# Early products over the whole of D, and copies of the states on ScalarE, in an eight-core hybrid mixer block

## The chip, the cores and the metric

The kernel runs on the 8 cores of one Trainium2 chip. Each core has one of the 8 batch elements and does the same work on it; no core talks to another. A time is the device time of one execution, taken on the slowest core. The profile is of one execution, and its page shows the slowest core.

## What is computed

One layer: a norm with a modulation made from a condition vector, two recurrent mixers side by side, a gated merge, an output projection, a second norm and a SwiGLU network, and a last norm. Cut to what matters:

```python
mod = (silu(c) @ w_ada + b_ada)[:, None, :]
sh1, sc1, gt1, sh2, sc2, gt2 = jnp.split(mod, 6, axis=-1)
h = rmsnorm(x, norm1_w) * (1.0 + sc1) + sh1
# hybrid_mixer
proj = h @ w_in
(qa, fa, ia, ga, qb, kb, vb, gb, gk_low, ma, mb) = jnp.split(proj, points, axis=-1)
f = lower_bound + (1.0 - lower_bound) * sigmoid(fa)
o_a = recurrence(silu(qa), 1.0 - f, ia, log(f))          # 8 heads, 128 x 128
gk = log_sigmoid(gk_low @ w_gk2 + b_gk2) / 16
o_b = recurrence(qb * 128 ** -0.5, kb, vb, gk)            # 4 heads, 128 x 256
# recurrence, chunk by chunk: S = exp(b_last) * S + k_dec^T v ; o = q exp(b) S + (masked scores) v
merged = sigmoid(ma) * (y_a @ w_up_a) + sigmoid(mb) * (y_b @ w_up_b)
x = x + gt1 * (merged @ w_o)
h = rmsnorm(x, norm2_w) * (1.0 + sc2) + sh2
x = x + gt2 * ((silu(gate) * up) @ w_ffn_out)              # gate, up = split(h @ w_ffn_in)
```

x has 2048 tokens of D = 2048 for each batch element.

## The kernel before

All activations are held transposed: 128 of the D features on the partitions, tokens along the row. D is thus 16 chunks (`kc`, 0 to 15), and a product of a block of 128 output columns over D is 16 matmuls of 128x128 weights against 512 tokens, for each of two halves (`hf`) of a stage. There are two stages (`s`) of 1024 tokens; the states of the recurrences are carried from the first to the second in `pers`.

Each engine has its own program, written out in its order (`pool_program`, `sp_program`, `pe_program`, `act_program`, `vec_program`), and they meet only at counters: `mm` counts TensorE's steps, `act` ScalarE's, `vec` VectorE's, and one counter for each weight buffer counts transfers. `Slots` keeps for each ring of buffers whose step frees the buffer. GpSimd's program issues nearly all weight loads (they turn f32 in HBM into bf16 in SBUF), in the order in which they are written; a wait in it holds back every load behind it.

**Prologue (stage 0 only).** x comes in 16 chunks; its squares are summed; the modulation's first two parts come as columns: `adc(n)`, 32 weight tiles of 512 KB (`w_ada_c`) in 8 buffers, each 16 matmuls with one output column on TensorE. Two of them (scale and shift of a chunk) free chunk kc: VectorE makes the scale, ScalarE writes `hT[kc]`. TensorE's loop over kc takes two `adc` products, then one matmul for each of four sums of head 0 (`first_products`: f and q of both halves), then the *early products* of that step. These are parts of the input projection for ten blocks that heads need later: `EARLY` names them as (head, block): block 24 is the output gate of head 0, 9 to 13 are f of heads 1 to 5, 36 to 39 are k of heads 8 to 11. `early(n)` makes product n over a piece of D, `early_part` on VectorE moves it from PSUM into an f32 tile `part` or adds it there. The piece n is loaded by `first_half(n)` into one of 8 buffers of 2 KB a partition, behind `adc(n)` of `EARLY_LOADS`. In the kernel before there are two pieces a block, chunks 0 to 7 (steps 8 to 12) and 8 to 12 (steps 13 to 15), and the last three chunks of each block are done in the heads: the weights for them come as tiles of 384 columns (`late` in `pool_program` and in `front`), and VectorE adds the sum to the part (`late` in `vec_program`).

**Heads.** Twelve heads follow, 0 to 7 of the first kind, 8 to 11 of the second. For head n TensorE makes q, the gate g and the next head's f or k from `hT` (16 matmuls a half, unless part of it is there), the transposed keys (`turn`), the scores, the chunks' key-value products (`kv`), the outputs of the head before (`out`) and the sums of its norm (`norm`). In heads 0, 2, 8 and 10 (0, 4, 8, 10 in stage 1) a group of values for several heads is made (`v_group`, L808, 128 matmuls). ScalarE makes tanh or silu, Ln, the exponentials, the copy of the turned keys (`copy_B5`), squares and roots. VectorE makes the running sums (`scan`), keys, queries, masks, results, and in stage 0 the rest of the modulation (`ada`, L1614), for which GpSimd loads a tile each.

VectorE also carries the states: `chain(s, n, hf)` goes through the chunks, each step `S = ebl * S + kv` in f32 (L1601, 128x128 or 128x256), written into a ring of three tiles `S` that hold 4 (or 2) states each. Behind each full group it copies the tile to bf16 (`states`, L1766, 128x512), from where `out` on TensorE reads it (L882). A head has 4 such groups, so there are 96 in the kernel. The wait of `out` is at L876. The waits of scores and norm are at L841 and L893.

Behind the heads come the merge, the projection and the network, in products of pairs of blocks with seven instead of eight block products (`seven`, L637); the change touches nothing of them but ScalarE's copies for head 11, which stand ahead of its squares in the first merge step.

## Time and profile before

| | |
|---|---|
| time, median of 3 runs | 3517.57 us (3517.5 to 3518.18) |
| profiled execution | 3524.57 us, span of its slowest core 3523.5 us |
| spans of the 8 cores | 3510.3 to 3523.5 us, granted clock 0.987 to 0.989 |
| TensorE (PE) busy | 3421.6 us, 97% |
| VectorE (DVE) busy | 2205.9 us, 63% |
| ScalarE (ACT) busy | 997.2 us, 28% |
| prologue, to the first value group | about 200 us |
| heads of stage 0, of stage 1 | about 200 to 600 us, about 1830 to 2275 us |

PE is TensorE, DVE VectorE, ACT ScalarE, POOL GpSimd. Lines are those of the kernel's file. A busy TensorE is one with a matmul in flight, at whatever clock: a matmul of 512 tokens is given with 379 ns from start to end, but the next one starts 216 ns behind it at the full clock of 2.4 GHz, 427 ns at 1.2 GHz. The granted clock is given as a share of 2.4 GHz. A timeline row holds several instructions of one line in a row, with the idle time of the engine ahead of it and what ended that.

### The profile page before, as it was taken

The numbers are of one execution on the slowest core, as the hardware profiler recorded it, in microseconds if no ns is written. First come the engines' busy times: TensorE is split into PE (matmuls) and PEld (weight loads), VectorE is DVE, ScalarE is ACT, GpSimd is POOL, SyncE is SP. The second block draws the span as 40 slices with busy tenths as digits, with TensorE's granted clock in tenths as the row PEclk, the third lists the DMA queues.
The fourth block names the chain that finished last, engine by engine and source line by source line (L and its number), as shares of the span: only waits on it lengthen the run. The fifth ranks groups of instructions, "written<-read, shape, count | busy, mean of one in ns | idle before, by whom it ended". The sixth has DMA issues, their size and how long they took to land.

```text
span 3523.5 us, 48968 instructions; the slowest of 8 cores (3510.3 to 3523.5 us)
## 1 busy us (share of the span) xinstructions
PE 3421.6 (97%) x17356; PEld 1593.1 (45%) x17356; DVE 2205.9 (63%) x3884; ACT 997.2 (28%) x1606; POOL 275.4 (8%) x523
## 2 busy tenths in 40 slices
PE   6789999999999999999999999999999999999998
PEld 2344444444444444444444444444444444444446
DVE  1368887786766756757477564454476575664746
ACT  3134543111242121120264443311124202111016
POOL 1111011111000000000010000000000000000000
PEclk8799999999999999999999999999999999999999
DMA  9965476996946554555487334354393454454553
GB/s 193 146 99 94 81 125 104 151 162 109 197 77 118 100 113 93 109 109 95 72 184 166 68 55 72 63 96 90 61 193 74 82 88 90 80 93 84 96 94 112
DMA packets 106961, 377.46 MB, mean 107 GB/s; under 512 B 11233, under 2 KB 28641, under 8 KB 90337
## 3 DMA queue, kind: packets, MB, share of 16 engines
q0 software_dynamic: 74736, 314.97, 52.3%
q1 hardware_dynamic: 31986, 59.36, 5.9%
q8 instruction: 144, 2.36, 0.3%
q14 instruction: 95, 0.78, 0.1%
HBM read 672.44 MB, written 16.78 MB: 196 GB/s over the span
## 4 chain that ended last, share of the span: by engine, by line
PE 82%; DMA 6%; DVE 6%; ACT 3%; issue 2%; SPq 0%; DVEq 0%; POOL 0%; ACTq 0%; POOLq 0%
PE PS L637 53%; PE PS L625 23%; PE PS L808 4%; DVE SB L1601 3%; DMA SB<-w_ada_c 3%; DMA SB<-xT 2%; DVE SB L1595 1%; DMA SB<-w_ada_l 1%; DVE SB L1614 1%; ACT L1263 0%; ACT SB L1257 0%; ACT SB L1196 0%; DVE SB L1697 0%; PE PS L893 0%; PE PS L1160 0%
## 5 line engine op out<-in xcount | busy, mean ns | idle before, releaser
L637 PE MATMUL PS<-SB 128*128 128x512 bf16 x8624 | 1867.9, 379 | 1.1 <-DVE SB L1595 1.1
L637 PEld LDWEIGHTS PS<-SB 128*128 128x128 bf16 x8624 | 842.8, 98 | 1021.1 <-issue 23.7
L625 PE MATMUL PS<-SB 128*128 128x512 bf16 (+2 forms) x5440 | 1164.5, 371 | 7.5 <-ACT SB L1489 3.4
L625 PEld LDWEIGHTS PS<-SB 128*128 128x128 bf16 x5440 | 519.7, 98 | 595.5 <-issue 23.7
L1595 DVE TENSOR_TENSOR SB<-PS,SB 128x512 f32<-128x512 f32 (+2 forms) x512 | 344.4, 675 | 652.0 <-PE PS L637 533.4
L1595 DVE TENSOR_TENSOR SB<-SB 128x512 bf16<-128x512 f32 (+6 forms) x772 | 448.5, 602 | 87.2 <-ACT SB L1430 20.3
L1598 DVE TENSOR_TENSOR SB<-SB 128x512 bf16<-128x512 bf16 (+3 forms) x901 | 461.5, 544 | 18.1 <-PE PS L637 5.5
L1601 DVE SCALAR_TENSOR_TENSOR SB<-PS,SB 128x512 f32<-128x512 f32 (+3 forms) x512 | 360.8, 713 | 160.6 <-PE PS L637 88.0
L1380 ACT ACTIVATE PS<-PS 128x512 f32<-128x512 f32 x166 | 96.6, 582 | 880.9 <-PE PS L637 880.9
L1601 DVE SCALAR_TENSOR_TENSOR SB<-SB,PS 128x128 f32<-128x128 f32 (+3 forms) x452 | 208.9, 464 | 199.4 <-PE PS L625 111.5
L808 PE MATMUL PS<-SB 128*128 128x512 bf16 x1024 | 225.2, 379 | 1.9 <-DMA SB<-w_v_l 1.8
L1614 DVE SCALAR_TENSOR_TENSOR SB<-SB 128x2048 bf16<-128x2048 bf16 x64 | 146.3, 2286 | 19.4 <-DMA SB<-w_ada_l 19.4
L808 PEld LDWEIGHTS PS<-SB 128*128 128x128 bf16 x1024 | 99.2, 98 | 120.2 <-issue 3.8
L1520 ACT ACTIVATE SB<-SB 128x512 f32<-128x512 f32 x82 | 51.6, 630 | 304.7 <-DVE SB L1595 304.6
L358 POOL DMA_DIRECT2D SB<-w_fi_l x86 | 45.4, 528 | 995.1 <-PE PS L637 795.7
L1385 ACT ACTIVATE SB<-PS 128x512 f32<-128x512 f32 x118 | 70.4, 597 | 134.7 <-PE PS L637 134.7
L1601 DVE SCALAR_TENSOR_TENSOR SB<-SB 128x512 bf16<-128x512 f32 (+1 forms) x112 | 78.5, 729 | 21.7 <-ACT SB L1257 16.3
L1524 ACT ACTIVATE SB<-PS 128x512 f32<-128x512 f32 x82 | 48.8, 596 | 145.2 <-PE PS L637 145.2
L1850 DVE CAST SB<-PS 128x512 bf16<-128x512 f32 x64 | 43.4, 687 | 52.2 <-PE PS L808 52.2
L348 POOL DMA_DIRECT2D SB<-w_in_l x78 | 42.0, 540 | 415.6 <-PE PS L808 116.9
L1430 ACT ACTIVATE SB<-SB 128x512 f32<-128x512 f32 x64 | 39.2, 628 | 124.5 <-DVE SB L1601 119.2
L1395 ACT ACTIVATE SB<-PS 128x512 f32<-128x512 f32 x72 | 43.0, 597 | 97.9 <-PE PS L637 67.7
(117 smaller groups left out, 1535.4 us busy)
## 6 DMA issues: line engine op xcount, KB each, us to landing
SB<-w_fi_l POOLq DMA_DIRECT2D x88, 1024.0 KB, 8.1
SB<-w_fp_l POOLq DMA_DIRECT2D x48, 768.0 KB, 7.0
SB<-w_in_l POOLq DMA_DIRECT2D x70, 512.0 KB, 7.4
SB<-xT SPq DMA_DIRECT2D x64, 512.0 KB, 14.8
SB<-w_ada_l POOLq DMA_DIRECT2D x64, 512.0 KB, 8.8
SB<-w_m_l POOLq DMA_DIRECT2D x32, 1024.0 KB, 9.6
SB<-w_ada_c POOLq DMA_DIRECT2D x32, 512.0 KB, 23.2
SB<-w_v_l POOLq DMA_DIRECT2D x32, 512.0 KB, 6.2
```

The lines of the kernel that those rows point to most:

```text
L358: e.dma_start(out=k.w2[i // 2][:, 0:n], in_=src).then_inc(*k.wl[i](name))
L625: ins = e.matmul(p, w[i], rhs[i], start=(i == 0), stop=(i == n - 1))
L637: ins = e.matmul(p, w[:, i * 128:i * 128 + 128], rhs[i], start=(first and i == 0), stop=(i == n - 1), skip_group_check=not first)
L808: ins = e.matmul(p, k.hT[c][:, tb * 128:tb * 128 + 128], ws[c // 4][:, (c % 4) * 512:(c % 4) * 512 + 512], start=(c == 0), stop=(c == 15))
L1380: e.activation(out=bank[f"{tag}.b"], in_=bank[f"{tag}.a"], func=AF.Copy).then_inc(*act(f"{tag}.ab"))
L1385: e.activation(out=ring_t[f"{tag}.t"], in_=bank[f"{tag}.c"], func=AF.Copy).then_inc(*act(f"{tag}.t"))
L1520: e.activation(out=k.r_t[f"{tag}.u"], in_=k.r_t[f"{tag}.u"], func=AF.Silu).then_inc(*act(f"{tag}.g1"))
L1524: e.activation(out=k.r_t[name], in_=bank[f"{tag}.a"], func=AF.Silu).then_inc(*act(name))
L1595: e.tensor_tensor(out=out, in0=a, in1=b, op=op).then_inc(*vec(name))
L1598: e.tensor_tensor(out=out, in0=a, in1=b, op=ALU.subtract).then_inc(*vec(name))
L1601: e.scalar_tensor_tensor(out=out, in0=a, scalar=s, in1=b, op0=op0, op1=op1).then_inc(*vec(name))
L1614: e.scalar_tensor_tensor(out=t, in0=t, scalar=1.0, in1=k.cond, op0=ALU.mult, op1=ALU.mult, accum_out=col(k.modr, m)).then_inc(*vec(f"mu{n} ...
```

## The change

- `E2, FULL = 16, 10`: all ten blocks are done over all of D ahead of the heads. `CUTS` cuts D into four stages of four chunks, so there are 40 pieces of 128 KB (before: 10 of 256 KB and 10 of 160 KB).
- `PIECES_AT` gives the step kc at which TensorE makes a piece: steps 3 to 14 take three, three, two, one, three, three, three, two, three, three, two, two of stages 0 to 2, in order, and all ten pieces of stage 3 stand behind step 15. A piece of step kc is loaded behind `adc(2 * kc + 3)`, those of stage 3 behind everything else of the prologue.
- The pieces lie in 12 buffers of 1280 bytes a partition in the slots 3, 5, 4, 2 of the weight ring (8 of 2 KB before); a load waits for the product twelve pieces ahead. Three loads of the ring and `ada(0)` wait for products of stage 3.
- No weights are loaded for the ten blocks in the heads, TensorE leaves their products out (`is_full` in `front`), VectorE the adds, and ScalarE and VectorE read `part`.
- VectorE adds each piece of stages 1 to 3 to the part: 20 copies and 60 adds, before 20 and 20, and 20 more in the heads.
- The 96 copies of states are made by ScalarE (`state`, an `activation` with Copy). Its order in heads 1 to 8: copies 0 and 1 of the head before, Ln of the first half, squares, copy 2, Ln of the second half, copy 3, exponentials, squares, both roots. In heads 9 to 11: Ln, Ln, copies 0 and 1, squares, exponentials, copies 2 and 3, squares, roots. Before, in heads 1 to 7, the first root stood ahead of the exponentials.
- `out` waits for ScalarE's copy, and a chain step that begins a tile of `S` waits for the copy of the group three back.

```diff
-E1, E2 = 8, 13
+E2, FULL = 16, 10
...
-EARLY_LOADS = {15: (0, 1), 17: (2, 3), 19: (4, 5), 21: (6, 7), 23: (8, 9), 25: (10, 11), 27: (12, 13), 29: (14, 15, 16), 31: (17, 18, 19)}
-EARLY_AT = {8: (0, 1), 9: (2, 3), 10: (4, 5), 11: (6, 7), 12: (8, 9), 13: (10, 11), 14: (12, 13), 15: range(14, 20)}
+CUTS = (0, 4, 8, 12, 16)
+PIECES_AT = {3: "0.0 0.1 0.2", 4: "0.3 0.4 0.5", 5: "0.6 0.7", 6: "0.8", 7: "0.9 1.0 1.1", 8: "1.2 1.3 1.4", 9: "1.5 1.6 1.7",
+             10: "1.8 1.9", 11: "2.0 2.1 2.2", 12: "2.3 2.4 2.5", 13: "2.6 2.7", 14: "2.8 2.9", 15: "3.0 3.1 3.2 3.3 3.4 3.5 3.6 3.7 3.8 3.9"}
...
+def is_full(s, c):
+
+    return s == 0 and PART.get(c, FULL) < FULL
...
 def early_buffer(k, n):
 
-    return k.sb(k.WOF + 8 * KB + 2 * KB * (6, 7, 2, 3, 4, 5, 0, 1)[n % 8], 1024, BF16)
+    return k.sb(k.WOF + 4 * KB * (3, 5, 4, 2)[n % 12 // 3] + 1280 * (n % 3), 640, BF16)
...
         if n == 0:
-            po.wait_ge(*k.mm.at("early.1.7"))
+            po.wait_ge(*k.mm.at("early.3.9"))
...
-    def first_half(n):
-        st_, i = n // 10, n % 10
-        k0, k1 = ((0, E1), (E1, E2))[st_]
-        if n >= 8:
-            po.wait_ge(*k.mm.at(f"early.{(n - 8) // 10}.{(n - 8) % 10}"))
+    def piece(n):
+        k0, k1 = chunks_of(PIECES[n])
+        if n >= 12:
+            po.wait_ge(*k.mm.at("early.%d.%d" % PIECES[n - 12]))
...
-        for i in EARLY_LOADS.get(n, ()):
-            first_half(i)
-    for i, n in ((4, 3), (2, 5), (3, 9)):
-        k.w1.use(f"early{i}", i, (k.mm, f"early.1.{n}"))
+        for p in PIECES_AT.get((n - 3) // 2, ()) if n % 2 else ():
+            piece(PIECES.index(p))
+    for p in PIECES_AT[15]:
+        piece(PIECES.index(p))
+    for i, n in ((4, 32), (2, 35), (3, 38)):
+        k.w1.use(f"early{i}", i, (k.mm, "early.%d.%d" % PIECES[n]))
...
-                if not (s == 0 and c in (0, 8)):
-                    late = s == 0 and c in PART
+                if not (s == 0 and c in (0, 8) or is_full(s, c)):
+                    late = is_late(s, c)
...
-        for n in EARLY_AT.get(kc, ()):
-            early(n)
+        for p in PIECES_AT.get(kc, ()):
+            early(PIECES.index(p))
...
+        if is_full(s, c):
+            return
...
-                    pe.wait_ge(*vec.at(f"{s}sbf.{n}.{c // gs}"))
+                    pe.wait_ge(*act.at(f"{s}sbf.{n}.{c // gs}"))
...
+    def state(s, n, g):
+
+        last = 3 if n < 8 else 1
+        name = f"{s}sbf.{n}.{g}"
+        q.wait_ge(*vec.at(f"{s}st.{n}.{g * (last + 1) + last - 1}"))
+        k.Sbf.use(name, None, (mm, f"{s}outs.{n}.{g // 2}"))
+        k.Sbf.ready(q, name)
...
+        e.activation(out=k.Sbf[name], in_=k.S[(4 * n + g) % 3], func=AF.Copy).then_inc(*act(name))
...
-            for hf in range(2):
-                (ln_f if A else ln_gate)(s, n, hf)
-            if n:
+            ln = ln_f if A else ln_gate
+            if 0 < n < 9:
+                state(s, n - 1, 0)
+                state(s, n - 1, 1)
+                ln(s, n, 0)
                 square(s, n - 1, 0)
-            if n and A:
-                root(s, n - 1, 0)
+                state(s, n - 1, 2)
+                ln(s, n, 1)
+                state(s, n - 1, 3)
+            else:
+                ln(s, n, 0)
+                ln(s, n, 1)
+                if n:
+                    state(s, n - 1, 0)
+                    state(s, n - 1, 1)
+                    square(s, n - 1, 0)
             exps(s, n, 0)
             exps(s, n, 1)
+            if n > 8:
+                state(s, n - 1, 2)
+                state(s, n - 1, 3)
             if n:
                 square(s, n - 1, 1)
-                if not A:
-                    root(s, n - 1, 0)
+                root(s, n - 1, 0)
                 root(s, n - 1, 1)
...
-            i = (k.nS + c // gs) % 3
-            return k.S[i][:, c % gs * dv:c % gs * dv + dv]
+            g = 4 * n + c // gs
+            if c % gs == 0 and g > 2:
+                q.wait_ge(*act.at(f"{s}sbf.{(g - 3) // 4}.{(g - 3) % 4}"))
+            elif c == 0 and s:
+                q.wait_ge(*act.at(f"{s - 1}sbf.11.3"))
+            return k.S[g % 3][:, c % gs * dv:c % gs * dv + dv]
...
-            if c % gs == gs - 1:
-                states(s, n, hf, c // gs)
```

## Rows read from the trace of the kernel before

**Rows 1.** Waits of TensorE in 50:120, 215:760 and 1850:2300: total, times, longest

```profile
PE PS L699 <- DMA SB<-w_ada_c: 32.2, 15, 4.5
...
PE PS L841 <- DVE SB L1601: 4.6, 7, 1.5
...
PE PS L625 <- DMA SB<-w_in_l: 3.3, 1, 3.3
...
PE PS L841 <- DVE SB L1601: 2.8, 7, 0.4
```

**Rows 2.** Busy time by stretch: each engine, clock, DMA share, GB/s

```profile
50.00:120.00 70.00, 28.76 (x348) 13.94 (x347) 16.19 (x39) 18.80 (x25) 12.18 (x23) 0.52 1.04 160
...
120.00:160.00 40.00, 34.67 (x227) 16.21 (x226) 14.48 (x27) 4.55 (x6) 7.41 (x14) 0.89 1.03 156
...
160.00:200.00 40.00, 36.89 (x256) 18.07 (x255) 22.33 (x38) 10.70 (x14) 6.01 (x12) 1.00 0.70 110
...
700.00:750.00 50.00, 50.00 (x233) 22.68 (x232) 41.55 (x58) 8.22 (x14) 9.54 (x18) 1.00 1.04 169
```

**Rows 3.** Timeline of TensorE, prologue to head 1: start, us, instructions, idle before

```profile
64.63 0.56 PE L699 MATMUL PS<-SB 128*128 128x1 bf16 x16 [1.15 <-DMA SB<-w_ada_c]
...
179.71 0.54 PE L699 MATMUL PS<-SB 128*128 128x1 bf16 x16 [1.61 <-DMA SB<-w_ada_c]
...
203.66 11.38 PE L808 MATMUL PS<-SB 128*128 128x512 bf16 x52 [1.80 <-DMA SB<-w_v_l]
...
234.32 1.44 PE L625 MATMUL PS<-SB 128*128 128x512 bf16 x3 [3.28 <-DMA SB<-w_in_l]
```

**Rows 4.** DMA by stretch (56:72, 100:120, 176:186): packets, MB, share of 16 engines

```profile
DMA packets 737, 2.69 MB, mean 168 GB/s; under 512 B 81, under 2 KB 81, under 8 KB 737
...
q0 software_dynamic: 737, 2.69, 103.3%
...
DMA packets 1131, 3.07 MB, mean 154 GB/s; under 512 B 127, under 2 KB 127, under 8 KB 1130
...
q0 software_dynamic: 1130, 3.06, 104.0%
...
DMA packets 599, 1.07 MB, mean 107 GB/s; under 512 B 79, under 2 KB 463, under 8 KB 597
...
q0 software_dynamic: 597, 1.04, 61.8%
```

**Rows 5.** Timeline of TensorE in the heads of both stages

```profile
311.82 0.22 PE L876 MATMUL PS<-SB 128*128 128x128 bf16 x1 [0.70 <-DVE SB L1601]
...
332.85 0.22 PE L876 MATMUL PS<-SB 128*128 128x128 bf16 x1 [0.87 <-DVE SB L1601]
...
421.36 0.38 PE L841 MATMUL PS<-SB 128*128 128x128 bf16 x4 [1.51 <-DVE SB L1601]
...
489.52 0.59 PE L893 MATMUL PS<-SB 128*128 128x512 bf16 x2
...
2021.29 0.38 PE L893 MATMUL PS<-SB 128*128 128x512 bf16 x1 [0.21 <-ACT SB L1296]
...
2025.99 0.38 PE L841 MATMUL PS<-SB 128*128 128x128 bf16 x4 [0.42 <-DVE SB L1601]
```

**Rows 6.** Timeline of ScalarE in the heads of stage 0

```profile
342.36 0.60 ACT L1196 ACTIVATE SB<-PS 128x512 f32<-128x512 f32 x1 [0.62 <-PE PS L893]
...
490.15 0.63 ACT L1254 ACTIVATE SB<-SB 128x512 f32<-128x512 f32 x1 [2.14 <-DVE SB L1697]
```

**Rows 7.** Timeline of VectorE in a head of stage 0

```profile
328.99 0.22 DVE L1782 COPY SB<-SB 128x128 f32<-128x128 f32 x1
...
345.69 1.41 DVE L1601 SCALAR_TENSOR_TENSOR SB<-SB 128x512 bf16<-128x512 f32 x2 [0.42 <-ACT SB L1263]
```

**Rows 8.** Groups by line and shape, 230 to 560 us: busy, mean ns

```profile
L1766 DVE CAST SB<-SB 128x512 bf16<-128x512 f32 x40 | 17.1, 427 | 4.1
...
L1271 ACT ACTIVATE SB<-SB 128x512 bf16<-128x512 f32 x2 | 1.1, 620 | 0.0
```

More of the change, by code:

```diff
@@ L127, in __init__ @@
         self.al = [self.counter(f"modulation{i}", 16) for i in range(8)]
-        self.hl = [self.counter(f"early{i}", 16) for i in range(8)]
+        self.hl = [self.counter(f"early{i}", 16) for i in range(12)]
         self.xl = [self.counter(f"x{i}", 16) for i in range(16)]
@@ L709, in early @@
     def early(n):
-        st, i = n // 10, n % 10
-        k0, k1 = ((0, E1), (E1, E2))[st]
+        st, i = PIECES[n]
+        k0, k1 = chunks_of(PIECES[n])
         w = early_buffer(k, n)
-        pe.wait_ge(*k.hl[n % 8].at(f"early{n}"))
+        pe.wait_ge(*k.hl[n % 12].at(f"early{n}"))
         for hf in range(2):
@@ L757, in front @@
         wname = f"{s}w{c}"
-        late = s == 0 and c in PART
+        if is_full(s, c):
+            return
+        late = is_late(s, c)
         p = take(tag, (vec, "late" + tag) if late else free)
@@ L1230, in source @@
         tag = f"{s}{kind}.{n}." + (f"{ec}.{hf}" if ec is not None else f"{hf}")
-        if s == 0 and c in PART:
-            q.wait_ge(*vec.at("late" + tag))
+        if is_full(s, c):
+            q.wait_ge(*vec.at(f"part.3.{PART[c]}.{hf}"))
             return H(k.part[PART[c]], hf)
@@ L1281, in copy_B5 @@
         e.activation(out=k.B5[n % 3], in_=bank[f"{s}tr.{n}"].bitcast(BF16), func=AF.Copy).then_inc(*act(f"{s}B5.{n}"))
+    def state(s, n, g):
[4 more added lines that the diff above has]
+        k.Sbf.ready(q, name)
+        if n == 0 and s and g == 0:
+            for h in range(2):
+                q.wait_ge(*k.ol[h][6].at(f"{s - 1}out{h}.6"))
+        e.activation(out=k.Sbf[name], in_=k.S[(4 * n + g) % 3], func=AF.Copy).then_inc(*act(name))
     def square(s, n, hf):
@@ L1402, in merge_a @@
                     if fc == 0 and row == 0 and hf == 0:
+                        for g in range(4):
+                            state(s, 11, g)
                         square(s, 11, 0)
@@ L1654, in early_part @@
             if st:
-                q.wait_ge(*vec.at(f"part.0.{i}.{hf}"))
+                q.wait_ge(*vec.at(f"part.{st - 1}.{i}.{hf}"))
                 add(name, part, p, part)
@@ L1676, in vec_program @@
             add(f"xn0.{kc}.{hf}", x, x, H(rs0, hf), ALU.mult)
-        for n in EARLY_AT.get(kc - 1, ()):
-            early_part(n)
-    for n in EARLY_AT[15]:
-        early_part(n)
+        for piece in PIECES_AT.get(kc - 1, ()):
+            early_part(*piece)
+    for piece in PIECES_AT[15]:
+        early_part(*piece)
     def late(s, kind, c, n, hf, ec=None):
-        if s or c not in PART:
+        if not is_late(s, c):
             return
@@ L1690, in late @@
         part = H(k.part[PART[c]], hf)
-        q.wait_ge(*vec.at(f"part.1.{PART[c]}.{hf}"))
+        q.wait_ge(*vec.at(f"part.2.{PART[c]}.{hf}"))
         add("late" + tag, part, bank[tag], part)
@@ L1711, in keys @@
             c = 28 + n
-            if s == 0 and c in PART:
-                q.wait_ge(*vec.at("late" + tag))
+            if is_full(s, c):
+                q.wait_ge(*vec.at(f"part.3.{PART[c]}.{hf}"))
                 p = H(k.part[PART[c]], hf)
@@ L1756, in mask @@
                         op=ALU.mult).then_inc(*vec(f"{s}mask.{n}.{hf}"))
-    def states(s, n, hf, g):
-        name = f"{s}sbf.{n}.{g}"
-        k.Sbf.use(name, None, (mm, f"{s}outs.{n}.{hf}"))
-        k.Sbf.ready(q, name)
-        if n == 0 and s and g == 0:
-            for h in range(2):
-                q.wait_ge(*k.ol[h][6].at(f"{s - 1}out{h}.6"))
-        e.tensor_copy(out=k.Sbf[name], in_=k.S[(k.nS + g) % 3]).then_inc(*vec(name))
     def chain(s, n, hf):
@@ L1790, in chain @@
             q.wait_ge(*vec.at(f"{s}st.{n}.{c - 1}" if c else f"{s}st.{n}.i"))
[L1791 to L1793 removed]
+            prior = k.S[(4 * n + c // gs) % 3][:, c % gs * dv:c % gs * dv + dv]
+            stt(f"{s}st.{n}.{c}", k.pers[n] if c == N - 1 else tile(c + 1), prior, col(k.ebl[f"{s}ebl.{n}"], c),
                 p[:, sl * dv:sl * dv + dv], ALU.mult, ALU.add)
[L1795 to L1796 removed]
     def scaled(s, n, hf, ec):
@@ L1865, in heads @@
     def heads(s):
-        k.nS = 0
         if s:
```

15 lines of the change are left out of this document (9 added, 6 removed).

## The prediction

> **What bounds the kernel now.** I read the waits of TensorE first, by stretch [rows 1], then the busy time of each engine in the same stretches [rows 2]. The reader should see two kinds of hole. Between 50 and 120 us TensorE is busy 28.8 of 70 us at a granted clock of 0.52, and 32.2 us of its idle time ends on a w_ada_c transfer, while the DMA share stands at 1.04: the prologue is bound by DMA. From 120 us on the early products (20 of them now, in 8 and 5 chunks) fill it, and DMA is still full until 160. In the heads of stage 0 (215 to 760) idle time is left in small waits, among them 4.6 us for the queries (L841) and 3.3 for one w_in tile. In stage 1 the queries cost 2.8 us. The rest of the kernel is TensorE at 50 of 50 us, where only what is taken off TensorE counts. So the question is what moves out of full stretches into the hole, and whether the hole gets longer by it.
>
> All sums are against the span of 3523.5 us of the profiled execution (3524.57 us in all), which lies 7.0 us above the median of 3517.57; I subtract the same difference from the median.
>
> **Products moved.** The last three chunks of ten blocks leave the heads: 10 x 2 halves x 3 = 60 matmuls. 52 took 11.38 us [rows 3], which the overlap of the last one's end makes 0.216 us each. They all ran in stretches where TensorE never rests long, so -13.0 us. VectorE loses 20 adds there and does 20 more in the prologue, where it is under half busy; cost nothing (without that cover 0.6 us each, 12 us).
>
> **The prologue.** TensorE's own work: 240 matmuls in steps 3 to 14 and 80 behind step 15, against 200 and 60. Steps 3 to 7 fall into the stretch at clock 0.52; with early products from 120 us on it was 0.89 [rows 2], so I let it rise behind the first product there too. A step with three pieces costs 24 x 0.216 = 5.2 us, plus 0.9 for the first products, 1.1 for two w_ada_c columns and a stall of 0.75, some 8 us, while two w_ada_c tiles of 3.2 us and three pieces need about 10 us of DMA. DMA thus stays the bound and TensorE keeps up.
>
> So the price is DMA's. Before the last w_ada_c tile lie 28 pieces of 128 KB (3.7 MB) where 17 loads of 256 and 160 KB lay (3.8 MB): the same bytes. Behind it lie 12 pieces (1.6 MB) where 3 loads lay (0.5 MB): 1.1 MB more. What is new is the row: 1 KB a partition, 128 packets each. Its price isn't in the trace, so I bound it by packets [rows 4]. From 56 to 72 us there are 656 data packets of 4 KB in 16 x 16 x 1.033 = 264 us of engine time: 0.40 us each. From 176 to 186 us, 518 of them in 99 us, 384 of 1.25 KB: (99 - 134 x 0.40) / 384 = 0.12 us. From 100 to 120 us, 1004 in 333 us, by their bytes 490 of 4 KB and 514 of 2 KB: (333 - 196) / 514 = 0.26 us, more than half of the long ones. A piece of 128 packets on 16 engines is then between 0.94 us (0.117 each) and 2.1 us (as dear as 2 KB). I take 1.15 us (0.145), nearer to the 1.25 KB row, since size is nearest there. TensorE took up the sixth w_ada_c tile at 64.63 and the last at 179.71 [rows 3]; a tile of 128 packets of 0.40 us is 3.2 us of DMA. Then the last one lands at about 64.6 + 26 x 3.2 + 28 x 1.15 + 1 (the constants) = 181 (before, waiting for TensorE's buffers had left DMA at a share of 0.70 in 160 to 200 us [rows 2]), the last piece at 195, and the four V tiles, 13 us of DMA plus a latency, at about 209.5. Their issue isn't late: it waits for the third piece of the last ten, which TensorE has done at about 192, and TensorE is through with all ten at 204. Before, the first V group waited for its last tile until 203.66 [rows 3]. **V starts +6 us**; bounds: -1.4 us (pieces at 0.82 us, by their bytes alone, V then paced by TensorE as now) and +11 (pieces at 1.3 us).
>
> **From the first V group to head 1.** Blocks 24 and 9 aren't loaded any more, so the 3.28 us that TensorE waited for w_in_l at 234.32 [rows 3] go, and with it three products behind it that took 1.44 us where three take 0.65: the clock had fallen for some six matmuls, 1.4 us. What is late next: the w_ada_l tiles of this group are issued from the last piece on (204 instead of 200), and head 1's query weights stand behind the third of them in GpSimd's queue. I put 1 us on that. Sum -3.7 us (bounds -4.7 and -1).
>
> **The loop of heads 1, 3 and 4.** The product of the states (out) starts at 311.82 for one head and at 332.85 for the next [rows 5]: a head is 21.03 us, of which TensorE waits 2.4, 0.87 of it right there. It is a ring: copied states 0 and 1 -> out(0) -> a product -> out(1) -> a product -> norm sum -> root (342.36), table load, silu [rows 6] -> queries (345.69), masks, late adds, chain of states (the last one began at 328.99) [rows 7]. Late adds leave the ring, 1.2 us. Four copies leave VectorE: 0.43 us each [rows 8], 1.7 us a head, but on ScalarE one costs 0.62 (the nearest form there, f32 to bf16 in SBUF). Copy 1 is ready at about 4.0 us behind the chain's first step (now out starts 3.86 behind 328.99); ScalarE's new order also squares the second half before the norm sum asks, so its 0.45 us go. The ring comes out at 19.4 us, -1.6 each, of which 1.3 are the six matmuls already counted. Beyond them -1 us for the three heads. If the ring paid for the dearer copies, four of them would add 2.5 us a head; that is the second rival.
>
> **Heads 5, 6, 7.** Their f products are whole, TensorE fills 24 of 24.8 us. The stalls of 0.2 and 0.4 us mostly go since VectorE is ahead by 1.7: -1.4 for 5 and 6. Head 7 waits 2.5 us for VectorE in three places, 1.51 of it at 421.36 [rows 5], behind an extra modulation product: -2.5.
>
> **Heads of four products (8 to 11, both stages).** Here ScalarE copies states 2 and 3 behind the exponentials, and those wait for VectorE's second scan. In stage 0 the second pair of exponentials began at 490.15, when the scan ended [rows 6]; without four copies and two late adds the scan ends at 486.9, the exponentials at 488.5, the copies at 489.7; out(1) on TensorE, behind the norm sum of 489.52 [rows 5], then comes at 489.3. A stall of about 0.3 us a head, +1 us in all (bounds 0 and +4).
>
> **Stage 1.** A head of 24.8 us holds 0.63 us of stalls (2021.29, 2025.99) [rows 5]. Exponentials come 2 us earlier since root(0) no longer stands ahead of them, so keys, root and queries do: -4 us of the 4.4 in seven heads (bounds -4.4 and +4, if copies push silu back 0.5 us a head). Ln of a head now stands behind copies 0 and 1 on ScalarE; the scans need it only when the chain ends, so nobody waits. Chain steps that reuse a state buffer wait for the copy three groups back, done 2 us before.
>
> Sum: -13.0 + 6 - 3.7 - 1 - 3.9 + 1 - 4 = **-18.6 us**: span 3504.9, median 3499.0. Its own range is 3493 to 3508.
>
> **Rivals.**
> *Short rows are dear* (ends slower). If a packet of 1 KB costs what one of 2 KB did, 0.26 us, a piece costs 2.1 us, 40 pieces 38 us more than I took, and no idle DMA is left to hide it: 3499 + 38 = 3537. It decides from 1.15 + 18.6 / 40 = 1.6 us a piece, 0.20 us a packet. For it: the 2 KB packets weren't half a 4 KB one. Against: the 1.25 KB ones were a third, 8 x 0.12 = 0.96 us for a load of 160 KB. The Trainium skill (DMA: Bandwidth & Descriptors, "Bandwidth") speaks for this rival: batch DMAs to at least 1 MiB, since each has about 2 us fixed. Twenty more DMAs with that fixed part in line would be 40 us, an estimate from that page, and the change would lose; the 160 KB loads of this trace don't bear it out.
> *ScalarE becomes the ring.* It is busy some 15 of 21 us in a head and gets 2.5 more. If each of 24 heads ends 0.7 us later instead of earlier, that is +17 and takes back -9.3: about 3516 to 3525 at worst; with half of it 3511. Against it: 6 us of a head's 21 are idle on ScalarE. The Trainium skill (ScalarE: Activation LUTs, "Rules for kernel authors") is on its side: plain arithmetic belongs on VectorE, which is faster for it. The two copies' prices in this trace agree with that.
> *The prologue takes it all for free.* With V at -1.4: 3499 - 7.4 = 3492.
> *The change doesn't do what it says*: pieces of steps 3 to 7 arrive too late to run there, and the 80 matmuls behind step 15 only stand where 60 stood plus more. V is then at +11 or later: 3504 to 3508.
>
> **How the numbers follow.** Forecast (3493 to 3508) 0.63; prologue free (under 3493) 0.11; ScalarE or a mix of bad ends (3508 to 3524) 0.18; short rows dear (above) 0.08. The range leaves out half of the ends: 3491 to 3514. 0.2% is 7 us, about what a measurement of this kernel tells from no change: faster means under 3510.5. Faster 0.82, same 0.11, slower 0.07.
>
> **What would show it.** The V group's last tile at about 209 (203 or 220 would be wrong); granted clock near 1 from 80 us on with dips at steps 6 and 7; no w_in_l wait at head 1; heads 3 and 4 at 19.4 us; queries' wait in stage 1 gone; a short wait of out on ScalarE's copies in heads 9 to 11. A wait of out on ScalarE of over 0.5 us in every head, or a piece over 1.6 us apart in landing, would make it wrong.

## The result, and the profile of the changed kernel

| | before | changed |
|---|---|---|
| median of 13 executions each, taken in turn | 3539.47 us | 3511.51 us |
| those in which every core had its full clock | 3517.5 to 3523.5 us | 3506.9 to 3512.8 us |
| ratio of these | | 0.997 (95%: 0.996 to 0.998) |

In some executions of either kernel a die (cores 0 to 3, or 4 to 7) runs at a lower granted clock; such executions are left out of the ratio, and such dies out of all that follows, among them cores 4 to 7 of the profiled execution of the changed kernel. The change saves about 8 us on the first chip, and on a second one, where it was run again, 9 (3518.6 to 3509.3 us, medians). 18.6 were forecast. It is faster, since the interval of the ratio leaves out 1, but by less than half of what I said, and the median of 3511.5 us misses the 3510.5 us that the prediction asks of "faster".

First TensorE's waits of core 0, in 50:215, 215:760 and 1845:2200 (total, times, longest). The lines have moved: L719 is L699 of before, L645 is L625, L830 is L808, L863 (scores, which wait for the queries) is L841, L883 (key-value products) is L861, L898 and L904 (`out`) are L876 and L882:

```profile
PE PS L719 <- DMA SB<-w_ada_c: 26.9, 14, 3.0
PE PS L719 <- DVE SB L1715: 6.9, 5, 3.7
...
PE PS L883 <- DVE SB L1823: 7.1, 5, 3.6
PE PS L863 <- DVE SB L1649: 4.8, 10, 1.4
...
PE PS L863 <- DVE SB L1649: 2.8, 7, 0.4
PE PS L645 <- DVE SB L1888: 2.5, 1, 2.5
...
PE PS L904 <- ACT SB L1315: 0.2, 1, 0.2
```

Against [rows 1]: w_in_l is gone from the heads, and `out` waits for ScalarE's copies (L1315) once, 0.2 us. The queries' waits have stayed: 4.8 us in stage 0 (4.6 before) and 2.8 in stage 1 (2.8). A wait of the key-value products (L883) for VectorE is new, 7.1 us with one piece of 3.6. Gone are the waits of the norm sums (L893 of before) for ScalarE's squares, here the kernel before in stage 0 and stage 1:

```profile
PE PS L893 <- ACT SB L1296: 3.1, 8, 0.4
...
PE PS L893 <- ACT SB L1296: 1.9, 7, 0.4
```

The busy time by stretch, core 0:

```profile
50.00:120.00 70.00, 41.97 (x360) 20.14 (x368) 27.31 (x54) 16.73 (x23) 20.17 (x38) 0.69 1.05 157
120.00:160.00 40.00, 30.39 (x228) 14.56 (x231) 20.80 (x37) 5.48 (x8) 9.54 (x18) 0.87 1.06 160
```

The hole of [rows 2] is filled further: 42.0 us of 70 at a clock of 0.69, where 28.8 at 0.52 stood. The clock near 1 from 80 us on that I wanted to see isn't there: 0.81 in 75:105, 0.77 in 105:135. TensorE's timeline, which answers to [rows 3] and [rows 5]:

```profile
181.94 0.54 PE L719 MATMUL PS<-SB 128*128 128x1 bf16 x16 [1.27 <-DMA SB<-w_ada_c]
...
187.52 17.43 PE L645 MATMUL PS<-SB 128*128 128x512 bf16 x78
204.78 1.46 PE L830 MATMUL PS<-SB 128*128 128x512 bf16 x6
...
237.37 0.61 PE L883 MATMUL PS<-SB 64*128 64x128 bf16 x8 [3.58 <-DVE SB L1823]
...
308.15 0.22 PE L898 MATMUL PS<-SB 128*128 128x128 bf16 x1
...
327.60 0.22 PE L898 MATMUL PS<-SB 128*128 128x128 bf16 x1
...
346.92 0.22 PE L898 MATMUL PS<-SB 128*128 128x128 bf16 x1
...
411.49 0.38 PE L863 MATMUL PS<-SB 128*128 128x128 bf16 x4 [1.41 <-DVE SB L1649]
...
2008.45 0.38 PE L863 MATMUL PS<-SB 128*128 128x128 bf16 x4 [0.43 <-DVE SB L1649]
...
2032.87 0.38 PE L863 MATMUL PS<-SB 128*128 128x128 bf16 x4 [0.42 <-DVE SB L1649]
```

On this core many steps of the forecast are there: the last w_ada_c tile at 181.9 (181 forecast), TensorE through the last ten pieces at 204.8 (204), heads of 19.4 us, in stage 1 heads of 24.4 instead of 24.8. Its span went from 3523.5 to 3505.4, **-18.1 us**. That this is nearly the forecast is luck: one execution stands against one, and core 0 was the slowest core of an execution 7 us above the median. The reason why the kernel gained only 8 stands in the view of the cores, here of the changed kernel on the second chip:

```profile
core 0: 3487.6 us, clock 0.993
core 1: 3511.3 us, clock 0.989
core 2: 3508.5 us, clock 0.989
core 3: 3486.6 us, clock 0.993
core 4: 3492.0 us, clock 0.992
core 5: 3505.3 us, clock 0.990
core 6: 3493.6 us, clock 0.991
core 7: 3502.4 us, clock 0.990
```

In each pair (0 and 1, 2 and 3, and so on) one core is early and the other late, and which one it is changes from execution to execution; the metric takes the late one. Every execution lists the span of each core, so I averaged them over the dies (19 for the changed kernel, 44 for the one before, same chip):

```
us                      mean core   slowest of a die   apart within a pair
before                  3512.0      3516.8              7.6
changed                 3497.7      3507.4             16.5
```

The mean core gained 14.3 us; 4.9 of these are lost because the slowest core of a die is now 9.7 above the mean instead of 4.8. That leaves 9.4.

### The profile page after: what moved, and what is told of

Read it like the earlier page. It is cut to its first block, busy times and chain, and to the rows that moved or that the text cites. A ratio compares the mean times of both kernels' runs of the same rounds, so it can differ in the third digit from the quotient of the medians.

```text
span 3556.9 us, 48883 instructions; the slowest of 8 cores (3486.7 to 3556.9 us)
## 1 busy us (share of the span) xinstructions
PE 3454.6 (97%) x17027; PEld 1612.9 (45%) x17356; DVE 2190.6 (62%) x3808; ACT 1049.4 (30%) x1702; POOL 279.8 (8%) x533
## 4 chain that ended last, share of the span: by engine, by line
PE 84%; DMA 6%; DVE 4%; ACT 3%; issue 2%; SPq 0%; DVEq 0%; POOL 0%; ACTq 0%; POOLq 0%
PE PS L657 53%; PE PS L645 25%; DMA SB<-w_ada_c 4%; PE PS L830 3%; DVE SB L1649 2%; DMA SB<-xT 1%; DMA SB<-w_ada_l 1%; DVE SB L1643 1%; DVE SB L1662 1%; ACT L1285 0%; PE PS L883 0%; ACT SB L1220 0%; SPq L547 0%; PE PS L1182 0%; ACT SB L1218 0%
## 5 line engine op out<-in xcount | busy, mean ns | idle before, releaser
L657 PE MATMUL PS<-SB 128*128 128x512 bf16 x8450 | 1894.4, 384 | 11.0 <-DVE SB L1643 1.1
L657 PEld LDWEIGHTS PS<-SB 128*128 128x128 bf16 x8624 | 851.4, 99 | 1048.9 <-issue 139.6
L645 PE MATMUL PS<-SB 128*128 128x512 bf16 (+2 forms) x5323 | 1169.7, 375 | 14.2 <-DVE SB L1888 3.5
L645 PEld LDWEIGHTS PS<-SB 128*128 128x128 bf16 x5440 | 527.7, 100 | 613.5 <-issue 60.4
L1643 DVE TENSOR_TENSOR SB<-PS,SB 128x512 f32<-128x512 f32 (+2 forms) x532 | 358.5, 675 | 663.7 <-PE PS L657 554.4
L1646 DVE TENSOR_TENSOR SB<-SB 128x512 bf16<-128x512 bf16 (+3 forms) x901 | 461.6, 545 | 14.3 <-PE PS L657 5.5
L830 PE MATMUL PS<-SB 128*128 128x512 bf16 x1002 | 222.9, 379 | 1.4 <-DVE SB L1773 0.2
L830 PEld LDWEIGHTS PS<-SB 128*128 128x128 bf16 x1024 | 99.3, 98 | 118.8 <-issue 2.2
L1888 DVE CAST SB<-PS 128x512 bf16<-128x512 f32 x64 | 43.4, 688 | 48.1 <-PE PS L830 48.1
L1315 ACT ACTIVATE SB<-SB 128x512 bf16<-128x512 f32 x96 | 58.3, 623 | 49.0 <-DVE SB L1649 48.7
```

Of the source, the lines that this page charges most:

```text
L645: ins = e.matmul(p, w[i], rhs[i], start=(i == 0), stop=(i == n - 1))
L657: ins = e.matmul(p, w[:, i * 128:i * 128 + 128], rhs[i], start=(first and i == 0), stop=(i == n - 1), skip_group_check=not first)
L830: ins = e.matmul(p, k.hT[c][:, tb * 128:tb * 128 + 128], ws[c // 4][:, (c % 4) * 512:(c % 4) * 512 + 512], start=(c == 0), stop=(c == 15))
L1315: e.activation(out=k.Sbf[name], in_=k.S[(4 * n + g) % 3], func=AF.Copy).then_inc(*act(name))
L1643: e.tensor_tensor(out=out, in0=a, in1=b, op=op).then_inc(*vec(name))
L1646: e.tensor_tensor(out=out, in0=a, in1=b, op=ALU.subtract).then_inc(*vec(name))
```

## The experiments

All ran on the second chip. "Mean core", "slowest" and "apart" are averages as above, over 11 to 19 dies each; they scatter from die to die, and their 95% intervals are plus or minus 0.6 to 1.3 us for the mean core, 0.7 to 1.6 for the slowest and 0.6 to 2.2 for "apart". V0 is the start of the first value group, as a mean of the profiled cores (of four cores for the kernel before and for the first of the two with w_ada_l ahead). The intervals of the ratios are wide beside the differences (about 0.1 to 0.3%), so I read the mean cores and the traces. All in one table:

```
us                                        mean core  slowest  apart   V0     ratio to before (95%)
before (profiled there again)             3511.7     3516.6    7.7    192.3  0.9995 (0.9961 to 1.0029)
changed                                   3497.7     3507.4   16.5    200.8  0.999  (0.9963 to 1.0016)
pieces alone                              3503.5     3512.8   14.7    200.9  0.9995 (0.9983 to 1.0007)
ScalarE's copies alone                    3504.5     3510.0    7.7    193.2  0.9983 (0.9971 to 0.9994)
28 of 40 loads left out                   3485.9     3496.9   16.9    190.4  0.9942 (0.9924 to 0.996)
rows of 512 B                             3502.0     3509.6   11.3    205.3  0.9983 (0.9972 to 0.9993)
rows of 3 KB                              3495.2     3502.6   10.9    199.0  0.9964 (0.995 to 0.9978)
pieces from step 7 on                     3498.2     3504.9    9.9    201.5  0.9966 (0.9953 to 0.9978)
first w_ada_l ahead, product in between   3497.0     3503.9    9.9    203.8  0.9971 (0.9955 to 0.9986)
first w_ada_l ahead, product last         3497.9     3504.5   10.5    200.7  0.9966 (0.9953 to 0.9979)
step 7 on, and w_ada_l ahead              3496.7     3502.4    8.3    203.9  0.9962 (0.9949 to 0.9975)
```

### The parts of the change

The changed kernel again:

> The changed kernel once more, beside the two halves of the change, for the spans of its cores and an undisturbed profile. Theory A (the gain of one core is what was forecast, about 18 us, but the kernel's time is that of the slowest core, and the cores of a pair drift apart in the longer full-rate DMA of the prologue): one core of each pair starts its first value group about 10 us behind the other and ends 15 to 20 us behind it; ratio to the kernel before 0.998. Theory B (the heads gave the gain back, with ScalarE as the ring): the heads of stage 1 are longer than in the kernel before, on every core; same ratio.

Only the pieces (the hunks of `pool_program`, `early`, `late`, `front`; states are copied on VectorE as before):

> Only the pieces over all of D; the states are copied by VectorE as before. Forecast by the terms of the sum: 60 matmuls gone (13.0), the wait and the slow clock behind the first group gone (3.7), prologue +6, late adds out of the ring, some 3: -13 us on one core. Theory A: the drift between the cores of a pair is there in full, since it comes from the prologue; the slowest core gains 3 to 6 us, ratio 0.998 to 0.999. Theory B: without ScalarE's copies the kernel is faster than the whole change, ratio 0.996 or less.

Only ScalarE's copies and its new order, early products as before ("copies alone" in the tables):

> Only the copies of states on ScalarE, with its new order; the early products are those of the kernel before. Forecast by the terms: heads 5 to 7 -3.9, stage 1 -4, second kind +1, heads 1, 3 and 4 at most -1.5 as the late adds stay: -7 us. Theory A: it comes through whole, as the prologue is the old one and the cores stay together: ratio 0.998. Theory B: slower than before by 2 to 10 us.

The mean core gains 8.5 us by the pieces (13 forecast) and 7.5 by ScalarE's part (7 forecast), 16.0 in sum; together they give 14.3. So neither part is bad by itself, and what is missing of the forecast is missing in the pieces. The pieces also bring all of the parting: 14.7 us within a pair with them alone, 7.7 with the copies alone, 7.6 before. By the slowest core the pieces gain 4.0 and the copies 6.8. Of the two theories the first holds: the heads give nothing back, the slowest core does.

ScalarE's part is two things, the copies and the new order, and no run parts them. The waits of the norm sums for ScalarE's squares, 3.1 and 1.9 us in the kernel before, stay with the pieces alone and are gone with the copies alone; squares come earlier by the order. `out` on the other hand does wait for the copies when they stand alone, here on core 1 of that kernel in 215:760:

```profile
PE PS L882 <- ACT SB L1293: 2.8, 7, 0.9
```

By stretch, mean of the profiled cores (V0 to V3: starts of the value groups of a stage; before and changed with all eight cores, each on its own chip):

```
us              to V0   V0-V1   V1-V2   V2-V3   to stage 1 V0   V0-V1   V1-V2   rest
before          197.8   65.3    166.9   83.0    1326.2          120.0   130.0   1428.1
changed         200.8   60.4    157.8   81.5    1322.4          118.8   128.4   1428.4
copies alone    193.2   64.5    160.6   84.2    1328.1          118.5   128.4   1428.3
pieces alone    200.9   60.6    161.5   81.1    1321.8          120.3   129.7   1427.9
```

### Where the cores of a pair part: the prologue

Before, profiled on the second chip:

> The kernel before, profiled on the chip of the other runs of this call, as their base: a mean core at 3512 us, the slowest core of a die at 3517, cores of a pair 8 us apart. Both theories expect the last w_ada_c tile to be taken up at about 178 us and no more than 4 us apart within a pair, and the first V group at about 198 (mean of eight cores). If this chip's prologue is quicker by itself, the V group stands at 193, and the 193 of the kernel with the ScalarE copies alone is nothing of its own.

The second chip's prologue was quicker by itself in this execution: last w_ada_c at 172.5 instead of 178.2, V0 at 192.3 instead of 197.8 (193.2 in the kernel with the copies alone, whose prologue is the same). Against these the changed kernel's V0 is 7.6 to 8.5 late. Within a pair the last w_ada_c tile comes 1.7 to 5.7 us apart before (both chips), and 6.0 to 9.8 in the changed kernel. TensorE by 30 us from 75 us on (busy, clock, DMA share, GB/s as counted where they land), the kernel before on the second chip, cores 0 and 1:

```profile
75.00:105.00 30.00, 13.26 (x164) 0.50 1.03 167
105.00:135.00 30.00, 20.34 (x154) 0.80 1.04 157
...
75.00:105.00 30.00, 11.57 (x145) 0.50 1.02 169
```

The changed kernel there, core 0 (early) and core 1 (late):

```profile
75.00:105.00 30.00, 22.29 (x173) 0.90 1.06 164
105.00:135.00 30.00, 24.98 (x180) 0.85 1.07 165
...
75.00:105.00 30.00, 23.16 (x156) 0.81 1.05 146
105.00:135.00 30.00, 22.79 (x181) 0.83 1.05 155
```

Both cores have their DMA engines busy without a break, but one moves 164 GB/s and the other 146. The sum of the pair fell too, from 336 to 310. All four pairs show it: one core at 163 to 166, the other at 144 to 146, and the latter is in each pair the one that ends late. The packets of the late core take longer: 0.168 us each for 1 KB and 0.402 for 4 KB on core 1, 0.142 and 0.382 on core 0. In these 30 us lie some 1000 packets of 1 KB on each core (eight pieces) among those of 4 KB, where the kernel before has 450 to 512 of 2 KB. Four kernels ask whether the loads do it. First, the loads of pieces 12 to 39 left out (TensorE doesn't wait for them, and their matmuls are made with stale weights):

```diff
+        if n >= 12:
+            return
         e.dma_start(out=early_buffer(k, n)...
...
+        if n < 12:
             pe.wait_ge(*k.hl[n % 12].at(f"early{n}"))
```

> The changed kernel in which only the first 12 of the 40 pieces are loaded (all 320 products are still made, 28 pieces with stale weights, so the output is not the reference's). Theory A (the pieces' loads between the w_ada_c tiles pull the two cores of a pair apart, and the slowest core is the kernel's time): 16 loads fewer ahead of the last w_ada_c tile; it comes at about 168 instead of 178, within 4 us inside a pair instead of 8.5; V starts at 191; spans of a pair 5 to 8 us apart instead of 16; time 3495 to 3500. Rival (the cores part for another reason, the order of work or the clock, and the loads only cost time): V at 191 too, but pairs stay 16 us apart: 3502 to 3505. If the loads were hidden: no change from 3511.

The mean core gained 11.8 us and V0 came at 190.4 (191 expected), so the loads aren't hidden: DMA bounds the prologue. But the pairs stayed 16.9 us apart. The rival is right on that: taking these loads away doesn't bring the cores together. Of the 12 loads that were left, eight lie in 75 to 105 us, and there cores 0 and 1 have the same 164 and 147 (in the other pairs too one core moves 161 to 163 and the late one 145 or 146):

```profile
75.00:105.00 30.00, 24.26 (x177) 0.84 1.06 164
105.00:135.00 30.00, 26.56 (x234) 1.00 1.05 172
...
75.00:105.00 30.00, 23.18 (x172) 0.85 1.05 147
105.00:135.00 30.00, 22.75 (x147) 0.77 1.05 166
```

The second line of each shows what then makes it grow: the early core works at a clock of 1.00, the late one, idle for 7.2 of the 30 us, at 0.77. It took up the last w_ada_c tile 13.8 us later.

Each piece as two transfers, with rows of 512 B:

```diff
-        e.dma_start(out=early_buffer(k, n)[:, 0:(k1 - k0) * 128], in_=...[EARLY[...][1], :, k0 * 128:k1 * 128])
+        m = (k0 + k1) * 64
+        for half, a, b in (("a", k0 * 128, m), ("", m, k1 * 128)):
+            e.dma_start(out=early_buffer(k, n)[:, a - k0 * 128:b - k0 * 128], in_=...[EARLY[...][1], :, a:b])
```

> The changed kernel with each piece loaded by two transfers of 512-byte rows: the same bytes, twice the packets (7168 more ahead of and behind the last w_ada_c tile). If a packet costs by its number (0.145 us whatever its size), 28 pieces ahead of the last w_ada_c tile cost 1.16 us more each: +32 us, V at 233, 3543. If it costs by its bytes: no change, 3511. Between (a packet of 512 B at 0.09 us): +8 to +10 us, 3520. By theory A the cores of a pair also part further as the stretch gets longer.

The mean core is 4.3 us later, V0 4.5: 28 pieces x 128 more packets (3584; the 7168 of the expectation is a slip) cost 4.6 us at the last w_ada_c tile (182.5 against 177.9), 4.6 x 16 / 3584 = 0.02 us for each packet more. Bytes count, hardly the number of packets. The cores part less (11.3), against what theory A said of a longer stretch.

Three pieces in one transfer, with rows of 3 KB (all weights from block 24, so the products are of wrong weights):

```diff
+        if n % 3:
+            return
...
-            po.wait_ge(*k.mm.at("early.%d.%d" % PIECES[n - 12]))
+            po.wait_ge(*k.mm.at("early.%d.%d" % PIECES[n - 10]))
...
-        e.dma_start(out=early_buffer(k, n)...
+        m = 1536 if n < 39 else 512
+        e.dma_start(out=k.sb(k.WOF + 4 * KB * (3, 5, 4, 2)[n % 12 // 3], m, BF16), in_=k.w_in_d[24, :, 0:m])
```

> The changed kernel with three pieces in one transfer of 3 KB rows (always from block 24, so that the weights are wrong and the output is not the reference's): the same bytes at the same steps, a third of the packets. Theory D (short rows part the cores): last w_ada_c within 4 us inside a pair, spans 8 apart. Rival E (where a transfer costs its engine less by the byte, the memory that a pair shares binds, and gives one core more): cores part as much as or more than with 1 KB rows, 9 us or more at the last w_ada_c, 16 in the span. The mean core tells the price of the 1 KB row: if 1 KB costs as a third of 3 KB, no change; if a packet has 0.04 us of its own, 28 pieces x 85 packets x 0.04 / 16 = 6 us earlier.

Last w_ada_c 3.3 us earlier than with 1 KB and 2.1 to 5.9 apart within a pair (8.1 on average with 1 KB, 4.2 here), spans 10.9 apart (8 expected). Cores 0 and 1 move the same in the critical stretch, 159 and 158 GB/s, and all eight lie at 157 to 160:

```profile
75.00:105.00 30.00, 23.94 (x192) 0.86 1.05 159
...
75.00:105.00 30.00, 23.27 (x194) 0.93 1.03 158
```

Rival E (more parting the cheaper the transfer) is out in this form; theory D, which puts it on short rows, fits here and fits badly with the 512 B, where the rates were uneven (144 and 156) but the last tile only 4.1 apart. Then no piece before step 7, so that half as many packets of 1 KB (512 and 593 on cores 0 and 1) lie in 75 to 105 us:

```diff
-PIECES_AT = {3: "0.0 0.1 0.2", 4: "0.3 0.4 0.5", 5: "0.6 0.7", 6: "0.8", 7: "0.9 1.0 1.1", ...
+PIECES_AT = {7: "0.0 0.1 0.2 0.3", 8: "0.4 0.5 0.6", ... 14: "2.2 2.3 2.4 2.5", 15: "2.6 2.7 2.8 2.9 3.0 ... 3.9"}
```

> The changed kernel with no piece before step 7: the nine pieces of steps 3 to 6 are spread over steps 7 to 14, and 14 pieces instead of 10 stand behind step 15. Theory D (1 KB rows between the w_ada_c tiles of 75 to 105 us, where the core that is behind moves 146 GB/s and the one ahead 164, part the cores of a pair): both cores at 166 to 170 GB/s there, as in the kernel before, last w_ada_c within 4 us inside a pair, spans of a pair 8 apart; V at 205 (four more pieces behind step 15, 1.73 us each, less two to four pieces of DMA ahead of it), mean core 3502, slowest core 3506. Rival E (the cores part wherever DMA stays full while TensorE waits for it, short rows or not, and the clock of the one behind falls): last w_ada_c still 8 apart, mean 3502, slowest core 3511.

In 75 to 105 us both cores are back at 167 and 169 GB/s, as theory D says:

```profile
75.00:105.00 30.00, 15.30 (x169) 0.50 1.03 167
105.00:135.00 30.00, 25.84 (x193) 0.92 1.05 153
...
75.00:105.00 30.00, 16.70 (x165) 0.56 1.04 169
105.00:135.00 30.00, 26.26 (x226) 0.94 1.05 160
```

But from 105 us on, with more pieces in the stream, they part again (153 and 160), and the last tile comes 4.0 to 9.0 apart, 7.0 on average: nearer to the 8 of the rival than to the 4 of theory D. It still is the better kernel: the slowest core gains 2.5 us though four more pieces stand behind step 15, since the spans are 9.9 apart instead of 16.5 and the mean core lost 0.5. The distance at the last tile is of four pairs of one execution each time and scatters: with the same pieces at the same steps the last kernel below has 3.5 on average. Shown is that the parting goes with the pieces in the full DMA stretch, and that with 1 KB rows from step 3 on the core with the lower rate is the late one in every profiled pair; not why one core is served better, nor why 512 B and 3 KB part them less than 1 KB.

### Where it grows: the first value group

In the run shown above, core 1 begins V0 9.8 us behind core 0 and V1 16.4 behind. VectorE and then TensorE of core 1, and its clock in three of the microseconds that follow:

```profile
227.58 1.27 DVE L1801 TENSOR_TENSOR SB<-PS,SB 128x512 bf16<-128x512 f32 x2
...
235.01 2.29 DVE L1662 SCALAR_TENSOR_TENSOR SB<-SB 128x2048 bf16<-128x2048 bf16 x1 [3.52 <-DMA SB<-w_ada_l]
...
237.78 0.69 DVE L1888 CAST SB<-PS 128x512 bf16<-128x512 f32 x1
```

```profile
238.62 0.61 PE L883 MATMUL PS<-SB 64*128 64x128 bf16 x8 [4.14 <-DVE SB L1823]
239.16 5.72 PE L645 MATMUL PS<-SB 128*128 128x512 bf16 x16
...
239.00:242.00 3.00, 3.00 (x12) 0.50 1.06 193
```

And of core 0 at the same place in its work:

```profile
222.25 2.29 DVE L1662 SCALAR_TENSOR_TENSOR SB<-SB 128x2048 bf16<-128x2048 bf16 x1 [0.53 <-DMA SB<-w_ada_l]
```

```profile
225.86 0.40 PE L883 MATMUL PS<-SB 64*128 64x128 bf16 x8 [1.15 <-DVE SB L1823]
226.19 3.63 PE L645 MATMUL PS<-SB 128*128 128x512 bf16 x16
```

The three w_ada_l tiles of this group share one buffer, so each is issued when VectorE is done with the one before, and the first one waits for the last piece (`early.3.9`). VectorE stands on the third, and the copy of the last value tile (L1888) stands behind it; the masks (L1801) are long done. The second half of head 0's key-value products (L883) needs that copy, so TensorE waits 3 us longer for it (the view names L1823, the instruction behind the copy), its clock falls to 0.50, and 16 matmuls take 5.72 us instead of 3.63. To take this out, the pieces go into three slots of 4 KB instead of four, so that the first w_ada_l tile has a place of its own, and only two of these products are left in the group:

```diff
-    return k.sb(k.WOF + 4 * KB * (3, 5, 4, 2)[n % 12 // 3] + 1280 * (n % 3), 640, BF16)
+    return k.sb(k.WOF + 4 * KB * (3, 4, 2)[n % 12 // 4] + 1024 * (n % 4), 512, BF16)
...
     # pool_program, behind the last piece; no wait for early.3.9
+    adas(1)
...
     # vec_program, in the loop over PIECES_AT[15]
+        if piece[1] == 6:
+            adas(1)
...
     # heads: products of w_ada_l behind value tiles 1, 3 and 6 of the first group
-... {0: (1, 3, 6), ...
+... {0: (1, 3), ...
```

> The changed kernel with the pieces in three buffers of 4 KB instead of four, so that the first w_ada_l tile has a buffer of its own: it is loaded behind the last piece, its product is made by VectorE between the parts of the prologue, and only two w_ada_l products are left in the first V group. Theory B (in the core that is behind, VectorE stands 3 to 4 us on each w_ada_l tile of the first V group, TensorE waits 5.2 us for the queries and then runs on a lower clock for 4 us): the slowest core gains 6 to 9 us, the first one 2: pairs 10 to 12 us apart, time 3502 to 3505. Theory A alone (only the prologue's transfers part the cores): both gain 2 us, pairs still 16 apart, 3509. If the loss is given back in the next heads: 3511.

The slowest core gained 3.5 us (6 to 9 expected), the pairs came to 9.9 from 16.5 apart; V0 fell back by 3.0. My reading is that the product of 2.3 us held the PSUM buffers up. With it behind the last part:

> As the kernel with the first w_ada_l tile ahead of the V group, but its product stands behind the last part of the prologue on VectorE instead of behind the seventh (there it held the PSUM buffers up, and V's start fell 2 to 3 us back). Theory B: V 2 us earlier than in that kernel, the rest the same: mean core 3495, slowest core 3502, pairs 10 apart. If the 2.8 us of VectorE only move behind the last part and delay head 0 by as much: 3504 as before.

V0 is back at 200.7. On all eight cores the key-value products now wait 1.7 us in this stretch, where they waited 2.2 to 5.2, and V0 to V1 takes 58.3 us instead of 60.4. How far the late core of a pair is behind, as a mean of the profiled pairs (late is the one that ends later):

```
us                                last w_ada_c   V0    V1    stage 1 V0   V1    end
before (first chip)               3.5            3.9   7.7   7.0          7.7   7.8
changed                           8.1            8.1   12.7  16.2         16.8  16.9
w_ada_l ahead, product last       8.1            8.1   8.4   9.5          13.3  13.4
step 7 on, and w_ada_l ahead      3.5            3.7   4.3   6.3          6.5   6.5
```

So the growth in the first value group, 4.6 us, is gone (0.3): it came from the third w_ada_l tile in this group. Averaged over all its executions the slowest core is at 3504.5, no better than the version before it: the mean core's 2 us were gone again by the second stage's first group (120.5 us against 118.8), where the pairs part by another 3.8. Both measures together:

> The pieces from step 7 on together with the first w_ada_l product ahead of the V group. Theories B and D together: V at 205, pairs 5 to 8 apart, the slowest core at 3500 to 3503. If the two aren't additive because V's later start already gives the w_ada_l tiles their time: 3506.

That is the best version: slowest core 3502.4, -14.4 us against before and -5.0 against the changed kernel, median 3504.45 us. The two measures nearly add up (2.5 and 2.9 us alone, 5.0 together); the gain over either alone, 2.1 to 2.5 us, is little more than the scatter of these averages.

## Why the prediction missed

**The step that failed** is the first of the sums: "All sums are against the span of 3523.5 us ... which lies 7.0 us above the median; I subtract the same difference." A forecast for one core was taken for that of the kernel. Before, the slowest core of a die is the mean plus 4.8, and by subtracting one difference I held that constant; it is the term that changed: +4.9 us. No rival of mine had it; the median lies where the prediction puts "ScalarE or a mix of bad ends", and ScalarE wasn't the cause.

**The term that was mis-sized** is "I put 1 us on that", for the w_ada_l tiles behind the last piece. I had the cause in hand (issued from the last piece on) and not the price: in a late core 3 us of waiting and 2 more of clock behind it. Nor did I have the path: I named head 1's query weights behind the third tile, and what TensorE waited for was the last value copy behind the third product, though the weights landed at 238.2 on that core, only 0.4 us before the wait ended. What it cost the mean core is 2.1 us (60.4 to 58.3 once the first tile is ahead).

**The rest of the sum**, on the mean core -18.6 forecast and -14.3 measured:
- V0 +6 us: +5.7 on core 0 of the first chip (+2.0 as a mean of its cores 0 to 3), +7.6 to +8.5 as a mean of the second, where the old prologue is quicker. With the 1 us too little above, this is a good part of what is missing on the mean core. The path was another: the last V tile landed at 207.2 on core 0 of the first chip, not at 209.5, and the wait of 1.80 us for it [rows 3] is gone.
- A piece of 1 KB rows: in 120 to 160 us the changed kernel's 3188 packets, some 1690 of 1 KB or less and 1144 of 4 KB, took 1.054 x 16 x 40 = 675 us of engine time; less 1144 x 0.40 that is 0.13 us a packet, 1.03 us a piece. The constant 0.40 makes this too low, as it does in the prediction's working: the trace's own times in this stretch are 0.365 us for a packet of 4 KB and 0.153 for one of 1 KB, 1.22 us a piece (1.15 taken, bounds 0.94 and 2.1). "Short rows are dear" is out. So is the prediction's estimate from the Trainium skill (DMA: Bandwidth & Descriptors, "Anatomy of one DMA — SWDGE (gpsimd) path"), which gives about 2 us fixed for each DMA, if that part is taken in line: with 40 transfers more in the kernel with 512 B rows V0 moved by 4.5 us and not by 80.
- VectorE in the prologue: it does 40 adds more there, not the 20 of the prediction (20 copies and 60 adds against 20 and 20), and its busy time in 50 to 120 us went from 16.2 to 27.3 us. TensorE's w_ada_c products wait for it 6.9 us in 50 to 215 (6.0 before), so putting this at nothing was nearly right.
- Products, first group to head 1, ring: V0 to V1 -4.9 us and V1 to V2 -9.1; the wait for w_in_l went, the period of heads 3 and 4 is 19.4 us as forecast. In the late cores 4.6 us of it are taken back by the wait for the last value copy.
- Head 7: waits of 1.41, 0.28 and 0.22 us are left where I had none (forecast -2.5, got -0.6). The long one is the queries' (L863), which was 1.51 us in [rows 5] (L841) and did not go when VectorE got less work.
- Heads 8 to 11: no stall of `out` (+1 forecast, 0 came).
- Stage 1: 0.4 us a head, 2.8 us in all instead of 4, and by one of the two waits only: the one for ScalarE's squares (0.21 us at 2021.29 in [rows 5]) went, the one for the queries, 0.42 us in each head, is still there (2.8 us before and after), though the prediction wanted it gone. On some cores the first group loses 2.5 us more: a stretch of VectorE waits until the output of stage 0 is written (7.0 us idle on a store), which the earlier start doesn't move.

**ScalarE becomes the ring**: no. Its copies take the 0.62 us forecast, and in the stretches shown TensorE waits for one of them, for 0.2 us. The rule of the Trainium skill (ScalarE: Activation LUTs, "Rules for kernel authors") that adds, multiplies and the like belong on VectorE agrees with the price of one copy here, 0.62 to 0.43 us, and not with what the kernel gained: ScalarE's part alone gave the mean core 7.5 us. How much of that is the copies and how much the order that brings the squares earlier isn't shown.

## What to carry to other kernels

Where each core works alone and the slowest gives the time, read the spans of all cores over many executions and forecast the mean core and the distance of the slowest from it as two terms. What is put into a stretch in which DMA is full on all cores can set them apart, here from 7.7 us within a pair to 14.7 and more; the lag doesn't heal (from the second stage's third value group to the end the cores take 1427.9 to 1428.4 us on average in every kernel of the table), and it grows at a wait that is only just covered. And a tile whose load waits for the last step of a stretch should get a buffer that is free earlier: here that took the 4.6 us of growth out of the first value group.

## What the runs showed of the hardware

- Two cores with the same program and DMA share (1.05) moved 164 and 146 GB/s over the same 30 us. Within a pair the spans vary against each other (correlation -0.94 over the 19 dies of the changed kernel, -0.61 over 125 dies of the kernel before); the differences of the two pairs of a die hardly do (-0.19 over 57 dies with 1 KB pieces from step 3 on).
- These rates count bf16 where it lands. The weights are read as f32, so what is read is twice as much: 328 and 292 GB/s, 620 for the pair, and 672 before. The Trainium skill (HBM Reference, "Specifications (TRN2)") says that the two cores of a domain share its bandwidth of about 716 GB/s, and that each gets about 358 with both streaming. The sums here come near to that, and the shares weren't equal with 1 KB rows among the long ones. That the memory that a pair shares binds, and serves one core better, fits both points; no run here shows it.
- Transfers with rows of 512 B instead of 1 KB cost 0.02 us for each packet more, and rows of 3 KB instead of 1 KB brought the last tile of the stretch 3.3 us forward.
- A wait of 4.14 us of TensorE costs more than itself: the granted clock was 0.50 in the 3 us behind it, and 16 matmuls took 5.72 us instead of 3.63. A wait of 1.15 us left them at 3.63.
